# Whole-tile copies of za from the second tile on, and a new order of work around the second tile's x and the sample group

### What is the reference?

```python
for layer in range(2):
    h = rmsnorm(x, norm_mix[layer])
    if layer == 0:
        p = h @ w_in_even                       # columns a | g | z, 512 each
        za = p[..., :512] * sigmoid(p[..., 512:1024])
        zb = p[..., 1024:]
        ca = causal_dwconv(za, hist_a, conv_a_w, conv_a_b)   # 31 taps per channel
        ya = silu(layernorm(ca))
        yb = multiscale_pool(zb, ...)           # windows 2, 4, 8, 16, then a 128x128 product per group
        x = x + concat([ya, yb]) @ w_out_even
    else:
        ...                                     # spatial gate and short convolution
    x = x + cross_attn(rmsnorm(x), mem_k, mem_v)  # 4 heads over 256 memory rows
    x = x + swiglu(rmsnorm(x))
y = rmsnorm(x, norm_final)
```

### What does the change do?

From the second tile on, one set of eight copies per queue moves all four channel groups of za, where two sets of eight moved two groups each; the convolution waits for that one set. For the first tile the sets stay, and GpSimd issues the first half of the second tile's x behind its first set. ScalarE squares that x behind the first pooling products and between the convolution's results, where it did so inside the first tile's sigmoids. VectorE adds the output product of tile 1 in one piece at the start of the next round, where it did so between the pooling groups of tile 2. In attention the sample's steps and one cache load are moved by a place.

```diff
--- before.py
+++ after.py
@@ -34,7 +34,7 @@
 
 
 def steps_of(b):
-    return (0, 0, 0, 2, 4)[b] if b < 5 else 2 if b < 15 else 3
+    return (0, 0, 1, 2, 3)[b] if b < 5 else 3 if b in (15, 16) else 2
 
 
 def mixer_part(b):
@@ -492,16 +492,18 @@
 
         def put_z4(p, t, half, shifts, kind):
 
-            c0 = 2 * half
-            p.wait_ge("v_za", (t, c0 + 1))
+            if t and half == 0:
+                return
+            c0 = 0 if t else 2 * half
+            p.wait_ge("v_za", (t, 3 if t else c0 + 1))
             if t:
-                p.wait_ge("m_conv", (t - 1, c0 + 1))
+                p.wait_ge("m_conv", (t - 1, 3))
             else:
                 p.wait_ge("v_zh", "pad")
             for s in shifts:
                 for j in range(4):
                     n = 540 if s < 3 else 539
-                    p.e.dma_start(out=Z4[32 * s:32 * s + 32, c0:c0 + 2, j, 0:n], in_=za[32 * j:32 * j + 32, c0:c0 + 2, s:s + n]).then_inc(*T.land(kind % half, (t, s, j)))
+                    p.e.dma_start(out=Z4[32 * s:32 * s + 32, c0:2 * half + 2, j, 0:n], in_=za[32 * j:32 * j + 32, c0:2 * half + 2, s:s + n]).then_inc(*T.land(kind % half, (t, s, j)))
 
         def pool_prog(p):
             e = p.e
@@ -523,7 +525,6 @@
                 e.dma_start(out=Win[0][:, k:k + 4], in_=win_e[0, :, k:k + 4]).then_inc(*T.land("d_win0" if k else "d_win0a", 0))
             for c in (1, 2, 3):
                 e.dma_start(out=Win[c], in_=win_e[c]).then_inc(*T.land("d_win%d" % c, 0))
-            e.dma_start(out=xT[1][:, 0:4, :], in_=x_t[1, :, 0:4, :]).then_inc(*T.land("d_xt1", 0))
             e.memset(ones_ln[:], 1.0 / 512.0)
             e.memset(ones_row[:], 1.0)
             e.memset(zaH[:], 0.0)
@@ -532,6 +533,8 @@
             e.iota(ii, pattern=[[1, 16]], base=1, channel_multiplier=0).then_inc(*T.tick("p_const", "all"))
             for half in range(2):
                 put_z4(p, 0, half, (2, 3), "d_zp%d")
+                if half == 0:
+                    e.dma_start(out=xT[1][:, 0:4, :], in_=x_t[1, :, 0:4, :]).then_inc(*T.land("d_xt1", 0))
             p.wait_ge("d_z41", (0, 1, 3))
             p.wait_ge("d_zp1", (0, 3, 3))
             e.dma_start(out=memT, in_=mem_t[:, :, :]).then_inc(*T.land("d_mem", 0))
@@ -653,10 +656,10 @@
             pool_cache(p, l, "q", 3)
             for n in range(NS):
                 pool_cache(p, l, "k", n)
-            for n in range(7):
+            for n in range(8):
                 pool_cache(p, l, "v", n)
             pool_gu(p, l, 0)
-            for n in range(7, 13):
+            for n in range(8, 13):
                 pool_cache(p, l, "v", n)
             pool_gu(p, l, 1)
             for n in range(13, NS):
@@ -907,8 +910,9 @@
             if t == 0:
                 p.wait_ge("v_prm", "CW")
             for c in cs:
-                p.wait_ge("d_z4%d" % (c // 2), (t, 1, 3))
-                p.wait_ge("d_zp%d" % (c // 2), (t, 3, 3))
+                half = 1 if t else c // 2
+                p.wait_ge("d_z4%d" % half, (t, 1, 3))
+                p.wait_ge("d_zp%d" % half, (t, 3, 3))
                 b = p.bank(("conv", t, c))
                 for q in range(8):
                     for j in range(4):
@@ -1012,7 +1016,7 @@
                     pe_fold_v(p, l, heads[0], 0)
                 if b >= 2:
                     transposed((b - 2) // 4, (b - 2) % 4)
-                if b == 3:
+                if b == 2:
                     p.wait_ge("v_h", (x, S))
                 if l and b == 2:
                     pe_ss(p, 1, 1)
@@ -1307,7 +1311,12 @@
             p.wait_ge("d_prm", 0)
             act_in(p, 0)
             act_pooly(p, 0, (0, 1, 2))
-            act_conv(p, 0, (0, 1))
+            act_sq_part(p, 1, 2)
+            act_sq_part(p, 1, 3)
+            act_conv(p, 0, (0,))
+            act_sq_part(p, 1, 0)
+            act_sq_part(p, 1, 1)
+            act_conv(p, 0, (1,))
             act_rstd(p, "mix0", 1)
             act_pooly(p, 0, (3,))
             act_conv(p, 0, (2, 3))
@@ -1485,8 +1494,6 @@
                 if c or t:
                     p.wait_ge("v_za", (t, c - 1) if c else (t - 1, 3))
                 e.activation(out=tmp0, in_=bk(("ev", t, c, "g"))[:, :], func=AF.Sigmoid).then_inc(*T.tick("a_sig", (t, c), frees=("ev", t, c, "g")))
-                if t == 0 and c == 3:
-                    act_sq_part(p, 1, 2)
                 if c == 0 and t:
                     act_ln(p, t - 1)
                 p.wait_ge("m_even", (t, c, "z"))
@@ -1499,9 +1506,6 @@
                     act_lny(p, t - 1)
                 if c == 1 and t == 3:
                     next(sample)
-                if t == 0 and c >= 2:
-                    for s in ((0, 1), (3,))[c - 2]:
-                        act_sq_part(p, 1, s)
 
         def act_in_sample(p):
             b = bk("evs")
@@ -1848,8 +1852,7 @@
             dve_kv(p, 0, 0)
             dve_kv(p, 0, 1)
             for t in (1, 2):
-                if t == 1:
-                    dve_out(p, "m0", 0)
+                dve_out(p, "m0", t - 1)
                 if t == 2:
                     dve_ln_sample_var(p, "a", aS[3])
                 dve_h(p, "mix0", t + 1)
@@ -1984,7 +1987,7 @@
 
             e = p.e
             if t:
-                for half in range(2):
+                for half in range(1 if t > 1 else 0, 2):
                     p.wait_ge("d_z4%d" % half, (t - 1, 1, 3))
                     p.wait_ge("d_zp%d" % half, (t - 1, 3, 3))
                 p.wait_ge("v_zbh", t - 1)
@@ -2013,8 +2016,8 @@
                 p.wait_ge("v_zh", (t, "out"))
             for g in (range(1, 4) if t else (3,)):
                 dve_pool(p, t, g)
-                if t >= 2:
-                    dve_out(p, "m0", t - 1, ((0, 2), (2, 4), (4, 8))[g - 1])
+                if t == 3:
+                    dve_out(p, "m0", 2, ((0, 2), (2, 4), (4, 8))[g - 1])
             e.tensor_copy(out=zbH[:], in_=zb[:, :, 512:527]).then_inc(*T.tick("v_zbh", t))
 
         def dve_lnvar(p, t):
```

### Where does the old version spend its time?

One profiled execution on the slowest core, in us unless ns is written; L12 is line 12 of the kernel. 1 busy time (PEld: TensorE's weight loads), 2 busy tenths in 40 slices (PEclk: granted clock), 3 DMA queues, 4 the chain that ended last, 5 costly groups with the idle time before them and its releaser, 6 DMA issues.

```text
span 1763.8 us, 28937 instructions; the slowest of 8 cores (1751.0 to 1763.8 us)
## 1 busy us (share of the span) xinstructions
PE 1707.4 (97%) x10964; PEld 826.5 (47%) x10964; DVE 843.6 (48%) x1480; ACT 557.5 (32%) x971; POOL 165.2 (9%) x263
## 2 busy tenths in 40 slices
PE   6898999999999999999999999999999999999997
PEld 2454454444445455444444445444444444444444
DVE  4555666564432422332487775656445224134246
ACT  3764766544111011011212214555431110110144
POOL 2322212011101000000100000110100000000000
PEclk9999999999999999999999999999999999999998
DMA  9984478868464614420630003695947122231013
GB/s 186 207 157 111 110 110 123 139 111 132 62 95 75 105 19 78 72 37 1 108 49 3 1 1 55 90 172 99 146 82 108 27 32 51 37 42 31 1 50 143
DMA packets 108805, 143.59 MB, mean 81 GB/s; under 512 B 7248, under 2 KB 78544, under 8 KB 107232
## 3 DMA queue, kind: packets, MB, share of 16 engines
q0 software_dynamic: 93552, 116.76, 42.1%
q1 hardware_dynamic: 13152, 22.45, 4.2%
q10 hardware_dynamic: 1968, 2.54, 0.4%
HBM read 226.84 MB, written 14.58 MB: 137 GB/s over the span
## 4 chain that ended last, share of the span: by engine, by line
PE 86%; DMA 7%; ACT 3%; DVE 2%; issue 1%; POOL 1%; SPq 0%; DVEq 0%; ACTq 0%; POOLq 0%
PE pb L711 84%; DMA xT<-x_t 2%; DMA W<-cv 2%; DMA xT<-wk_x 1%; DMA W<-wq_x 1%; PE pb L995 1%; ACT hA L1413 1%; DMA xT<-wv_x 1%; PE pb L1082 0%; DVE xT L1973 0%; PE pb L1104 0%; ACT W L1522 0%; SPq L504 0%; DMA W<-W 0%; PE pb L1292 0%
## 5 line engine op out<-in xcount | busy, mean ns | idle before, releaser
L711 PE MATMUL pb<-hA,slots 128*128 128x512 bf16 x3920 | 857.2, 379 | 1.4 <-DVE hA L1930 0.7
L711 PEld LDWEIGHTS pb<-hA,slots 128*128 128x128 bf16 x3920 | 380.9, 98 | 456.7 <-issue 6.0
L711 PE MATMUL pb<-W,slots 128*128 128x512 bf16 (+2 forms) x1760 | 364.7, 367 | 0.4 <-DVE W L2261 0.4
L2261 DVE TENSOR_TENSOR W<-W,pb 128x512 bf16<-128x512 f32 x168 | 115.5, 688 | 456.9 <-PE pb L711 428.3
L1688 ACT ACTIVATE W<-pb 128x512 f32<-128x512 f32 x168 | 100.2, 597 | 649.6 <-PE pb L711 649.5
L711 PEld LDWEIGHTS pb<-W,slots 128*128 128x128 bf16 x1760 | 166.8, 98 | 186.2 <-issue 0.6
L2282 DVE TENSOR_TENSOR xT<-xT,pb 128x512 f32<-128x512 f32 x248 | 169.1, 686 | 109.4 <-PE pb L711 109.4
L711 PE MATMUL pb<-slots,hA 128*128 128x512 bf16 x640 | 145.8, 382 | 0.6 <-ACT sm L1435 0.3
L1930 DVE SCALAR_TENSOR_TENSOR hA<-xT,prm,W 128x512 bf16<-128x512 f32 x128 | 87.7, 746 | 45.1 <-ACT W L1429 45.1
L1973 DVE TENSOR_TENSOR xT<-xT,pb 128x512 f32<-128x512 f32 x128 | 83.6, 682 | 44.8 <-PE pb L711 44.5
L711 PEld LDWEIGHTS pb<-slots,hA 128*128 128x128 bf16 x640 | 61.0, 98 | 74.4 <-issue 7.2
(11 more groups left out here) (279 smaller groups left out, 1245.8 us busy)
## 6 DMA issues: line engine op xcount, KB each, us to landing
W<-cv POOLq DMA_DIRECT2D x24, 512.0 KB, 10.5
slots<-w_gate POOLq DMA_DIRECT2D x12, 768.0 KB, 10.1
slots<-w_up POOLq DMA_DIRECT2D x12, 768.0 KB, 13.8
slots<-w_down POOLq DMA_DIRECT2D x6, 1536.0 KB, 22.2
y_t<-xT SPq DMA_DIRECT2D x7, 1024.0 KB, 3.9
W<-ckt POOLq DMA_DIRECT2D x12, 512.0 KB, 17.2
hA<-ckt POOLq DMA_DIRECT2D x12, 512.0 KB, 22.1
xT<-x_t POOLq DMA_DIRECT2D x5, 1024.0 KB, 17.4
```

The source lines that it names most:

```text
L711: inst = p.e.matmul(out, lhsT=l, rhs=r, start=start and i == 0, stop=stop and i == n - 1)
L2261: p.e.tensor_tensor(out=act[:, f - g_first(g), t, :], in0=silu_buf(p, l), in1=bk(("u", l, f, t))[:, :], op=ALU.mult).then_inc(*T.tick("v_a ...
```

### What were the times without the change?

| | |
|---|---|
| time, median of 3 runs | 1766.08 us (1763.95 to 2048.62) |
| the profiled execution's own time | 1765.31 us |
| its span on the slowest core (core 6) | 1763.8 us |
| TensorE busy | 1707.4 us (97%) |
| VectorE busy | 843.6 us (48%) |
| ScalarE busy | 557.5 us (32%) |
| the chain that ended last: TensorE, DMA, ScalarE, VectorE | 86%, 7%, 3%, 2% |

### What was expected?

TensorE was taken as busy nearly the whole span, so only its waits and slow-clock stretches could be won: 4 + 6.5 + 2 = 12.5 us off 1766.1, giving 1753.5 us, range 1745 to 1763.

### Did it help?

Slower: a run takes 0.60% more time than it did.

The changed kernel is slower by 0.6%: ratio to the kernel before 1.0060, 95% interval 1.0046 to 1.0074, which is some 10.6 us of 1766.17 us. The profiled execution took 1773.92 us, its slowest core (core 5) 1772.4 us. The median of all 12 runs, 1930.61 us (1771.82 to 2082.07), can't be used, since in many of them the cores of a die ran slower for a reason outside the kernel; the ratio leaves those out. The forecast was 1753.5 us, 12.5 us the other way.

A forecast was written before the change was run, and what follows sets the result against it.

The forecast's parts named there:

- 4 us at the opening: First convolution and second tile's norm sum: copies first, squares behind pooling; 4 us and not 6, as x lands no earlier.
- 6.5 us at the third tile: Third tile's norm sum: adds behind the pooling free the sample step; 2.6 + 3.1 + 1.7 less new waiting, 6.5 us.
- 2 us in attention: Attention, where cache and wq loads cost 5.9 + 2.1 us: first query block one step earlier frees its buffer, 2 us.
- nothing for the whole-tile copies: Later tiles: whole-tile copies halve the issues; TensorE has other work between, so they neither add nor cost.
- both chains: Opening: the chains to TensorE's first convolution and to the second tile's norm sum, each forecast to start about 4 us earlier.
- The strongest way to slower: Second tile's x lands several us later behind eight copies; norm, key and value weights slip, one more clock drop; about 1774 us.

### Why was the prediction wrong?

The forecast was 12.5 us faster: 4 us at the opening, 6.5 us at the third tile, 2 us in attention, nothing for the whole-tile copies. The kernel became about 10.6 us slower (ratio 1.0060, interval 1.0046 to 1.0074). Each part was timed alone on the kernel before. The time is that of the slowest core; the last column has, from the same executions, the change of the mean span of the eight cores:

| part | forecast | measured alone | mean of the cores |
|---|---|---|---|
| whole-tile copies | 0 us | +6.2 us (ratio 1.0035) | +6.3 us |
| attention steps and cache load | -2 us | +5.1 us (1.0029) | +3.3 us |
| opening | -4 us | +3.9 us (1.0022) | +3.9 us |
| adds of tile 1 in one piece | -6.5 us | -7.8 us (0.9956) | -6.2 us |
| sum | -12.5 us | +7.4 us | +7.3 us |

The parts add up to +7.4 us; the whole measured +10.6 us. Each ratio is uncertain by about 0.15%, 2.6 us, which covers the difference of 3.2 us. The mean span gives no sign that the parts make each other worse: in the profiled executions it rose by 7.9 us, from 1756.8 us in the kernel before to 1764.7 us in the changed one.

**The main cause is the whole-tile copies of za, the largest of three losses: alone they cost 6.2 us.** (By the slowest core alone, the attention's 5.1 us could be as large; the mean span, 6.3 against 3.3 us, sets them apart.) The step that failed was that TensorE has other work between the products and the convolution, so that these copies cost nothing. That looked at the copies' own reader alone. The reader that suffered stands behind them in the same DMA queue: the third and fourth blocks of key weights. With halves, the first eight copies went out at 77.9 us and the DMA engines worked on them while VectorE made the second half of za. With whole tiles the engines' share fell to 0.05 at 88 to 90 us, all the copies started at 91 us, and the first weight block issued behind them at 95.4 us took 13.5 us to land; TensorE stood 5.0 us (from 104 to 109 us) and the granted clock showed 0.50, half of 2.4 GHz, at 110 to 112 us, so that the 32 products took 5.1 us in place of the 3.66 us of the run with the weights ahead. The value weights, whose buffers come free only by those products, followed late too (3.8 us of waiting against 1.2). This shows on every core: the wait for key weights was 0.5 us on average and 1.3 at most before, and 3.0 to 5.0 us after. Four runs bear it out. Copies alone on the kernel before brought a 4.5 us wait for the key weights and +0.35%; taking them out of the changed kernel all but removed the wait (0.2 us) and won 0.23%; issuing the two key weight blocks ahead of the copies, with the copies left whole, removed the wait and won 0.41%, 7.2 us; and taking out the opening left the wait in place (3.7 us). The Trainium skill (DMA: Bandwidth & Descriptors, section Two DMAs through the same engine are not ordered) says that within one queue of one DMA engine descriptors start in order, which would be how weights stand behind copies. The traces agree as far as they go: ahead of the copies the two blocks landed at 93.4 and 99.6 us and TensorE took them up at 102.6 us without idling; behind the copies the first landed at 108.9 us. But ahead of them they were also issued 8 to 10 us earlier, into engines that were nearly idle, and no run separates the order in the queue from the earlier issue.

**The opening.** The step was that with the copies of the first tile issued ahead of the second tile's x, and the squares of that x behind the pooling, both chains would start about 4 us earlier. Neither did. The gain was sized from the slowest core, which stood 4.15 us before its first convolution and ran it partly at half clock (5.32 us). That core waited 4.7 us for the first tile's copies in all; over the eight cores it was 2.2 us on average, and five of them ran that convolution at full clock (3.64 us) already. With the new opening the wait was 2.3 us, and the convolution started at 44.9 us on average in place of 44.4; the changed kernel's slowest core was the earlier of the two by 1.2 us (45.75 against 46.91 us), which is a difference between cores. The other chain became later by an error about slack. The first half of the second tile's x used to be squared at 42.5 to 44.5 us; that held up the last sigmoid, which the change cures, but it was done while the second half was still on its way (its squares ran at 47.7 and 49.7 us). The change squared the second half first and the first half last, behind it and behind three evacuations of 0.7 us each. The last squares ran at 52.98 to 54.98 us, and the norm sum started at 54.18 in place of 52.16 us after 4.80 us of idle time and took 3.55 in place of 1.90 us at half clock. On all eight cores TensorE had no such wait before and 2.2 to 6.6 us after, and the norm sum started 4.7 us later on average (53.3 against 48.6 us). I had checked when x would land and not in which order the four squares would then stand. Alone the new opening cost 3.9 us; taken out of the changed kernel it gave 3.4 us back. The strongest way to slower that I had named, x landing later and pulling the weights with it, named the right neighbourhood but the wrong link: with the old opening back in the changed kernel the weights' wait stayed, at 3.7 us. That its 1774 us lies near the measured time is luck.

**The third tile.** Here the forecast held. With VectorE's adds of tile 1 in one piece, waits of 2.6 and 3.1 us and a half-clock norm sum were to go, 6.5 us in all. Alone the adds in one piece won 7.8 us (interval 4.8 to 10.9), and in that run's timeline the square pass overlaps the output product and the norm sum takes 1.89 us. The changed kernel has this gain too (its norm sum there runs at 173.25 us in 1.89 us, after one wait of 1.2 us); it lies under the losses.

**Attention.** The step was that taking the first query block a step earlier frees its buffer earlier and wins 2 us of waits for cache and weights. The wait for the query weights did go, 2.0 us on average and on all eight cores. But a step put into a block where TensorE hangs on ScalarE's results displaces waits rather than filling them: 1.4 us in each layer for the folded values, 1.7 us for the row factors, 3.6 us more than before. The wait for the sample's value cache stayed in the range it has without this edit (4.3 us on average in the kernel before, 3.9 with the edit alone). That accounts for a net 1.6 us of a mean span that grew by 3.3 us, and of the slowest core's 5.1 us; what the rest is was not found.

**The size of the copies' part.** Putting the halves back into the changed kernel won only 4 us, though the slowest core then waited 4.8 us less for key weights and 3.3 us less for value weights. Part of this is the choice of core: over the eight cores the two waits fell by 5.6 us on average. The rest lies within the noise, as two intervals of 0.15% to either side leave the 4 us uncertain by more than 3 us. The same holds for the 7.2 us won by moving the key weights ahead, which is more than the copies cost alone.

### What carries over to other kernels?

When copies are merged, look at two things besides their reader: what the DMA engines did in the time before the last piece is ready, and which transfer stands next in the same queue. A transfer that is needed soon belongs ahead of a bulk block that is needed late. When an engine's work is moved out of a wait, check that the wait wasn't the free time in which it had been hidden. A wait read on the slowest core is one sample: look at all the cores before it is put into a sum, as here 4.7 us on one core was 2.2 us on average. And a change of four parts needs four prices: here one good part of 7.8 us lay under three bad ones.

### What did the runs show that I had not expected?

Blocks behind a merged copy suffered more than the copy itself. In the changed kernel, at 88 to 110 us, SyncE's copies of 135.0 KB took a median of 8.2 us to land, against 5.7 us for those of 67.5 KB at 88 to 104 us in the kernel before; the two key weight blocks behind GpSimd's copies took 14.4 us against 9.0 us, though over the tile the same bytes were copied. From the issue table of each kernel for that stretch (line, engine, count, KB each, median us to landing), before and then after:

```profile
xT<-wk_x POOLq DMA_DIRECT2D x2, 512.0 KB, 9.0
W<-W SPq DMA_DIRECT2D x8, 67.5 KB, 5.7
```

```profile
W<-W SPq DMA_DIRECT2D x8, 135.0 KB, 8.2
xT<-wk_x POOLq DMA_DIRECT2D x2, 512.0 KB, 14.4
```

Halving the number of issues won nothing visible: GpSimd's eight issues took 4.38 us in place of twice 4.25 to 4.29 us, and its queue was not what anyone waited for. The weights still went out 2.1 us later than before: the copies in front of them wait for the last part of za in both kernels, and tile 1's products began 1.9 us later (61.58 against 59.64 us).
